# One context expert tile of the first layer moved into norm and projection of the second layer's latents

## The chip, the cores and the metric

One Trainium2 chip, and the kernel runs on one of its cores. The metric is device time in microseconds (us); before the change it is 4780.65 us, the median of 3 runs from 4780.35 to 4783.63. Engines are named as the profile names them: PE (TensorE) with PEld (its weight loads), DVE (VectorE), ACT (ScalarE), POOL (GpSimd), SP (SyncE, which only issues DMAs).

## What is computed

A backbone of two layers over 512 latent tokens and 256 context tokens of width 1024, all in fp32. A layer does, for latents `x` and context `xc`:

```
h  = rms(x,  norm1) * (1 + sc1)  + sh1          # rows of a modulation vector per stream
hc = rms(xc, norm1) * (1 + csc1) + csh1
p, pc = h @ w_in, hc @ w_in                     # 2832 columns: qkv 1536 | z 512 | a, b 16 | FNet 256 | conv 512
o, oc = gated DeltaNet scans; latents start from the context's final states
x  = x  + gt1 * mix(p, o);    x  = x  + gt2 * peer(rms(x, norm2) ...)
xc = xc + cgt1 * mix(pc, oc); xc = xc + cgt2 * peer(rms(xc, norm2) ...)    # not in the last layer
```

`peer` picks 128 experts for each token (8 heads, 16 each of 16384) and computes `sum_k gw_k * gelu(u_k . h) * v_k`. The last layer's context is needed only for its keys, values and gates, which feed the scan's start states.

## The kernel before

Tokens are worked in six tiles of 128 rows: tiles 0 and 1 are context, 2 to 5 latents. Every layer runs a row of phases, each one block with an instruction stream per engine and a barrier of all engines at its end (`phase`, L79): `norm_in`, `projection`, `branches`, `gdn_tiles`, `gdn_scan`, `mix_out`, `peer`. The order inside a phase is the order in which the streams are written; engines meet only by semaphores.

`norm_in` (L194) loads the tiles' rows and the modulation rows, squares on ACT, scales and shifts on DVE, turns each tile on PE (L297) and copies it to `hT` on ACT (L253). `projection` (L306) goes over 18 chunks of 128 columns. SP keeps three chunks of weights loaded (L354); PE multiplies a chunk with the 512 latent columns (L366) and, where `whole(c)` says so, with the 256 context columns (L369); ACT evacuates it (L417), DVE convolves it over three taps (L504 to L509), ACT applies Silu (L422) and for the q and k chunks Square (L430), whose column sums PE makes (L379, L380). Between them DVE works the 62 taps of the conv module (L489). Then come the token tiles with the z columns (L390, L392), the context's 16 columns alone (L395), ACT's Silu (L459), and the inverse lengths, spread by PE (L406, L407) and applied by DVE (L523). `branches` (L541) does FNet, the conv module's norm, and the gates' arithmetic on tiny tiles (L614 to L632).

`peer` (L1684) is a loop over tiles and their 128 slots. For a slot POOL issues an indirect gather of 128 rows of 8 KB, u and v of one expert for each token, 1 MB in all, into a ring of eight (L1784). DVE takes the dot of u and h (L1798), ACT makes Gelu (L1880), the weight (L1883) and a diagonal matrix of the coefficients (L1888), and PE adds diagonal times v into two PSUM banks (L1943). A row buffer is free when PE's sum of its slot is done. Scoring and picking of the next tile's experts (`Scoring`) is cut into pieces that stand between the slots; beside a layer's last tile there is nothing to score. After a tile's last slot DVE adds the gated sum to the rows (L1808, L1813) and SP stores them.

In the first layer `peer` takes tiles 0 to 5 in this order, so the last is a latent tile; the second layer's `norm_in` begins when its rows are stored.

## Time and profile before

| | us |
|---|---|
| median of the runs | 4780.65 |
| the profiled execution: span | 4787.0 |
| PE busy | 3932.4 (82%) |
| DVE busy | 2902.6 (61%) |
| ACT busy | 1637.4 (34%) |
| POOL busy | 1607.5 (34%) |
| DMA, mean rate over the span | 313 GB/s |

A busy time is the time in which the engine has an instruction in work. A matmul in fp32 shows as two records of PE, each with its own weight load.
### The profile page before, as it was taken

Reading aid. Unit: us, or ns where it says so; the run is one execution under the profiler, and the core shown is the slowest. Engines: PE = TensorE matmul, PEld = TensorE weight load, DVE = VectorE, ACT = ScalarE, POOL = GpSimd, SP = SyncE. Lnnn points to the kernel's source line nnn. Section 1 sums busy time; section 2 is a strip of 40 time slices with the busy share of each in tenths; the row PEclk is TensorE's granted clock in tenths of the full one; section 3 lists DMA queues with packets and bytes.
Section 4 is the critical chain, followed back from the end, with each engine's and each line's share of the span. In section 5 each row is a group of like instructions: output and inputs, shape, how many; then the busy total and the mean of one; then the engine's idle time right before and its main releaser. Section 6 shows DMA issues by size and latency. Waiting matters only on the chain. (4 is left out here: it accounts for less than half of the span.)

```text
span 4787.0 us, 54866 instructions
## 1 busy us (share of the span) xinstructions
PE 3932.4 (82%) x19040; PEld 2008.1 (42%) x19040; DVE 2902.6 (61%) x5969; ACT 1637.4 (34%) x5129; POOL 1607.5 (34%) x1485
## 2 busy tenths in 40 slices
PE   5998887897887888888877769897689788788777
PEld 2566754342443433433422225586434244343222
DVE  2734456686685775866864436244658667678544
ACT  1112331433333334334333322233133433434333
POOL 0003320443444444443443300153044444444332
PEclk7999998999999999999999989898899999999999
DMA  6111282999999999999999941002299999999998
GB/s 246 45 47 57 80 297 91 421 421 416 421 418 421 411 420 419 409 421 418 414 421 421 419 176 49 23 3 91 90 420 421 421 421 416 421 415 417 421 421 342
DMA packets 260726, 1498.69 MB, mean 313 GB/s; under 512 B 24320, under 2 KB 62592, under 8 KB 90080
## 3 DMA queue, kind: packets, MB, share of 16 engines
q0 software_dynamic: 184320, 1342.26, 67.6%
q1 hardware_dynamic: 76128, 152.92, 8.8%
q8 instruction: 151, 2.47, 0.2%
q14 instruction: 127, 1.04, 0.1%
HBM read 1484.50 MB, written 10.58 MB: 312 GB/s over the span
## 5 line engine op out<-in xcount | busy, mean ns | idle before, releaser
L1943 PE MATMUL ps<-peeb,pediag 128*128 128x512 f32 x5120 | 2460.6, 614 | 637.3 <-ACT pediag L1888 623.0
L1798 DVE CUSTOM_DVE_ANT_0 pedot<-peeb,hc 128x1024 f32<-128x1024 f32 x1280 | 1568.3, 1225 | 1048.8 <-DMA peeb<-in_experts_dram,eid 1025.7
L1784 POOL DMA_INDIRECT peeb<-in_experts_dram,eid x1280 | 1365.3, 1067 | 2175.9 <-PE ps L1943 1827.1
L1943 PEld LDWEIGHTS ps<-peeb,pediag 128*128 128x128 f32 x5120 | 899.4, 191 | 2090.2 <-ACT pediag L1888 1376.8
L1880 ACT ACTIVATE pege<-peact 128x1 f32<-128x1 f32 x1280 | 258.4, 202 | 1637.2 <-DVE peact L1798 1636.8
L1888 ACT ACTIVATE pediag<-cst,pege 128x128 f32<-128x128 f32 x1280 | 513.7, 401 | 41.9
L1883 ACT ACTIVATE pege<-pege,gw 128x1 f32<-128x1 f32 x1280 | 376.7, 294 | 41.6
L1344 PEld LDWEIGHTS ps<-qkvT,arena 128*128 128x128 f32 x2048 | 253.5, 195 | 64.1 <-issue 64.1
L366 PE MATMUL ps<-hT,pjw 128*128 128x512 f32 x576 | 257.1, 601 | 15.3 <-DMA pjw<-in_w_in_dram 15.3
L1344 PE MATMUL ps<-qkvT,arena 128*128 128x128 f32 x2048 | 253.1, 277 | 0.0
L1009 POOL TENSOR_TENSOR hT<-cst,gate 128x512 f32<-128x512 f32 x12 | 12.6, 1053 | 562.8 <-SPq L778 562.7
L366 PEld LDWEIGHTS ps<-hT,pjw 128*128 128x128 f32 x576 | 109.2, 192 | 150.0 <-issue 132.8
L1543 PE MATMUL ps<-w_out,hT 128*128 128x512 f32 x320 | 144.6, 607 | 5.5 <-DMA w_out<-in_w_out_dram 5.5
L988 DVE TENSOR_TENSOR gdX<-gdX,ps 128x512 f32<-128x512 f32 (+1 forms) x120 | 75.3, 633 | 114.5 <-PE ps L866 98.5
L1048 POOL TENSOR_TENSOR hT<-hT,cst 128x512 f32<-128x512 f32 x72 | 91.9, 1278 | 155.9 <-PE ps L853 87.3
L1315 ACT ACTIVATE peq<-ps 128x128 f32<-128x128 f32 x128 | 35.5, 277 | 267.2 <-PE ps L1344 267.2
L1798 DVE DVE_READ_ACCUMULATOR2_ANT peact<- 128x1 f32 x1280 | 104.9, 82 | 0.0
L853 PE MATMUL ps<-gdX,hT 64*64 64x64 f32 x1920 | 78.9, 228 | 27.0 <-DVE gdX L988 21.6
L504 DVE TENSOR_SCALAR arena<-arena,prm 128x768 f32<-128x768 f32 (+1 forms) x24 | 14.3, 598 | 138.8 <-ACT arena L417 138.5
L369 PE MATMUL ps<-hT,pjw 128*128 128x256 f32 x416 | 94.0, 379 | 0.0
L1543 PEld LDWEIGHTS ps<-w_out,hT 128*128 128x128 f32 x320 | 61.1, 196 | 77.3 <-issue 77.3
L489 DVE SCALAR_TENSOR_TENSOR acc<-pjlat,prm,acc 128x512 f32<-128x512 f32 x120 | 90.1, 751 | 3.6
(295 smaller groups left out, 3393.2 us busy)
## 6 DMA issues: line engine op xcount, KB each, us to landing
arena<-in_w_mod_dram SPq DMA_DIRECT2D x24, 1024.0 KB, 14.4
peeb<-in_experts_dram,eid POOLq DMA_INDIRECT x1280, 15.2
pjw<-in_w_in_dram SPq DMA_DIRECT2D x36, 512.0 KB, 3.8
arena<-in_peer_wq_dram SPq DMA_DIRECT2D x8, 2048.0 KB, 16.5
scmw<-in_w_mod_dram SPq DMA_DIRECT2D x12, 1024.0 KB, 7.2
qkvT<-x_rows SPq DMA_DIRECT2D x18, 512.0 KB, 7.8
w_out<-in_w_out_dram SPq DMA_DIRECT2D x4, 2048.0 KB, 11.1
hT<-in_w_mod_dram SPq DMA_DIRECT2D x6, 1024.0 KB, 7.5
```

Of the source, the lines that this page charges most:

```text
L366: last = nc.tensor.matmul(ps[:, b, 0:SEQ], w[:, c % RING, k, :], hT[:, k, CTX:T], start=k == 0, stop=k == KD - 1)
L369: last = nc.tensor.matmul(ps[:, b + 1, 0:CTX], w[:, c % RING, k, :], hT[:, k, 0:CTX], start=k == 0, stop=k == KD - 1)
L489: link(nc.vector.scalar_tensor_tensor(out=out, in0=src, scalar=tap, in1=out, op0=ALU.mult, op1=ALU.add))
L1048: nc.gpsimd.tensor_tensor(blk[:, n % 2], ra[:, t % 2], mask(f"B{n}"), ALU.mult).then_inc(block_ready, 1)
L1344: last = self.nc.tensor.matmul(self.kit.ps[:, 4 + q % 2, 0:P], self.kit.wq[:, i, q * P:(q + 1) * P], self.hT[:, i, :], start=i == 0, stop= ...
L1543: last = nc.tensor.matmul(ps[:, q % 2, :], mixT[:, k, t * P:(t + 1) * P], w[:, k, half * 512:(half + 1) * 512], start=k == 0, stop=k == KD ...
L1784: nc.gpsimd.indirect_dma_start(eb[:, g % RING, :], None, table, bass.IndirectOffsetOnAxis(eid[:, j % 2, k:k + 1], 0)).then_inc(e_in[g % RI ...
L1798: nc.vector.tensor_tensor_reduce(out=dot_out[:], in0=eb[:, g % RING, 0:D], in1=hc[:, j % 2, :], scale=1.0, scalar=0.0, op0=ALU.mult, op1=A ...
L1880: nc.scalar.activation(ge[:, g % 2, 0:1], act_v[:, j % 2, k:k + 1], ACT.Gelu_apprx_tanh).then_inc(gelu_ready, 1)
L1883: nc.scalar.activation(ge[:, g % 2, 1:2], ge[:, g % 2, 0:1], ACT.Copy, scale=gw[:, j % 2, k:k + 1]).then_inc(weighed, 1)
L1888: nc.scalar.activation(diag[:, g % DIAGS, :], ident, ACT.Copy, scale=ge[:, g % 2, 1:2]).then_inc(diag_ready, 1)
L1943: last = nc.tensor.matmul(ps[:, half, :], diag[:, g % DIAGS, :], eb[:, g % RING, D + half * 512:D + (half + 1) * 512], start=k == 0, stop= ...
```

## The change

The order of tiles is now latents first, then context: 2, 3, 4, 5, 0, 1 in the first layer. Its `peer` works five of them; tile 1 is only scored there (its experts `kit.eid`, weights `kit.gw` and rows `kit.hc` stay), and all of its 128 slots are worked in the second layer, by a `HeldTile` whose pieces stand inside `norm_in` and the new `projection_latents`. Norm and projection there take the latents alone: four tiles, 512 columns. The held tile's slots: POOL gathers into a ring of six rows; DVE dots, ACT makes Gelu, weight and diagonal (three diagonals in turn), PE sums in PSUM banks 1 and 3. Eight slots stand in the norm, six in each of the 18 chunks, three in each of four token tiles. DVE works six slots in each of the first six chunks and lets the convolutions lag by six chunks. After `branches` a new phase `context_in` finishes the tile (gate, residual), norms both context tiles, and projects their keys, values and gates. The phases' own changes follow the shorter arrays.

```diff
-def norm_in(nc, kit, L, hT, qkvT):
+def norm_in(nc, kit, L, tiles, hT, spare, held=None):
...
                 nc.scalar.activation(ss[:, 2, :], ss[:, 1, :], ACT.Sqrt).then_inc(root_ready, 1)
-                for t in range(NT):
+                if held:
+                    held.act(act, 4)
+                for t in range(n):
                     act.wait_ge(turned, t + 1)
-                    b = 2 * (t % 2)
+                    b = B0 + 2 * (t % 2)
                     nc.scalar.activation(hT[:, :, t * P:(t + 1) * P],
                                          ps[:, b:b + 2, :].rearrange("p b (k n) -> p (b k) n", n=P),
                                          ACT.Copy).then_inc(hT_ready, 1)
+                    if held:
+                        held.act(act, 1)
...
+                if held:
+                    held.pe(pe, 4)
+                for t in range(n):
...
                     last.then_inc(turned, 1)
+                    if held:
+                        held.pe(pe, 1)
...
+                def _(pool):
+                    held.gathers(pool, HELD_IN_NORM + HELD_RING)
+
+HELD_RING = 6
+HELD_DIAGS = 3
+HELD_IN_NORM = 8
+HELD_A_CHUNK = 6
+
+class HeldTile:
...
+        self.on_dve = [False for g in range(SLOTS)]
...
+    def gathers(self, pool, upto):
+
+        for g in range(self.issued, min(upto, SLOTS)):
+            if g >= HELD_RING:
+                self.free(pool, g - HELD_RING)
+            self.nc.gpsimd.indirect_dma_start(
+                self.rows[g % HELD_RING], None, self.table,
+                bass.IndirectOffsetOnAxis(self.eid[:, g:g + 1], 0)).then_inc(self.e_in[g % HELD_RING], 16)
...
+    def dve(self, dve, n):
+
+        for g in range(self.dots, self.dots + n):
+            row = self.rows[g % HELD_RING][:, 0:D]
+            dve.wait_ge(self.e_in[g % HELD_RING], 16 * (g // HELD_RING + 1))
+            self.nc.vector.tensor_tensor_reduce(out=row, in0=row, in1=self.h, scale=1.0, scalar=0.0, op0=ALU.mult,
+                                                op1=ALU.add, accum_out=self.act_v[:, g:g + 1]).then_inc(self.dotted, 1)
...
+    def act(self, act, n):
+
+        for g in range(self.scaled, self.scaled + n):
+            act.wait_ge(self.dotted, g + 1)
+            self.nc.scalar.activation(self.ge[:, g:g + 1], self.act_v[:, g:g + 1], ACT.Gelu_apprx_tanh
+                                      ).then_inc(self.gelu_ready, 1)
...
+                if i >= HELD_DIAGS:
+                    act.wait_ge(self.summed, i - HELD_DIAGS + 1)
+                self.nc.scalar.activation(self.diag[:, i % HELD_DIAGS, :], self.kit.c("ident"), ACT.Copy,
+                                          scale=self.coef[:, g:g + 1]).then_inc(self.diag_ready, 1)
...
+    def pe(self, pe, n):
+
+        for g in range(self.sums, self.sums + n):
+            if not self.on_dve[g]:
+                i = self.n_pe[g]
+                pe.wait_ge(self.diag_ready, i + 1)
+                for half, b in enumerate(self.BANKS):
+                    last = self.nc.tensor.matmul(self.kit.ps[:, b, :], self.diag[:, i % HELD_DIAGS, :],
+                                                 self.rows[g % HELD_RING][:, D + half * 512:D + (half + 1) * 512],
+                                                 start=i == 0, stop=i == self.n_pe[SLOTS] - 1)
+                last.then_inc(self.summed, 1)
+
+def projection_latents(nc, kit, L, hT, qkvT, zs, ab, fT, acc, held):
...
+                for c in range(NF):
+                    pe.wait_ge(w_in[c % RING], 16 * (c // RING + 1))
+                    if c >= 2:
+                        pe.wait_ge(proj_read, c - 1)
+                    b = 2 * (c % 2)
+                    for k in range(KD):
+                        last = nc.tensor.matmul(ps[:, b, :], w[:, c % RING, k, :], hT[:, k, :],
+                                                start=k == 0, stop=k == KD - 1)
+                        if k == KD - 1:
+                            last.then_inc(proj_ready, 1)
+                        if k not in (1, 4):
+                            held.pe(pe, 1)
+                    q = c - LAG - 1
+                    if 0 <= q < NU:
...
+                        nc.tensor.matmul(ps[0:NU, 4, :], one, sq[:, q % 2, :], start=q == 0, stop=q == NU - 1
+                                         ).then_inc(sum_ready, 1)
...
+                    for k in range(KD):
+                        tok = hT[:, k, t * P:(t + 1) * P]
...
+                        if k in (2, 5, 7):
+                            held.pe(pe, 1)
...
+                for c in range(NF):
+                    held.act(act, HELD_A_CHUNK)
+                    n = c - NCV
+                    if n < 0:
+                        evacuate(c, (aT if c < 2 else gT)[:, c % 2, :], ACT.Copy if c < 2 else ACT.Sigmoid)
+                    elif n < NQKV:
+                        if n >= 2:
+                            act.wait_ge(y_ready, n - 1)
+                        evacuate(c, pT[:, n % 2, :], ACT.Copy)
+                    else:
+                        evacuate(c, fT[:, n - NQKV, :], ACT.Copy)
+                    n = c - LAG
+                    if 0 <= n < NQKV:
+                        silu(n)
+                    if 0 <= n < NU:
+                        square(n)
...
+                for c in range(NF):
+                    n = c - LAG
+                    if n < 0:
+                        held.dve(dve, HELD_A_CHUNK)
...
+                        continue
...
+                    held.dve(dve, 1)
+                    dve.wait_ge(proj_read, NCV + n + 1)
...
+                    for i, m in enumerate(range(n * TAPS_EACH, (n + 1) * TAPS_EACH)):
+                        if i in (0, 2, 3, 5):
+                            held.dve(dve, 1)
+                        if m < 2 * CONV_K:
+                            tap_rows(m // CONV_K, m % CONV_K)
+
+def context_in(nc, kit, L, qkvT, ab, gate, yacc):
...
+                link(nc.vector.tensor_tensor(wide(moved), wide(gate_c), ps[:, 1:4:2, :], ALU.mult))
+                dve.wait_ge(x_in, 16)
+                nc.vector.tensor_tensor(xb[:, 1, :], xb[:, 1, :], moved, ALU.add).then_inc(x_ready, 1)
...
+                for c in range(NK):
+                    conv(c)
+                dve.wait_ge(ab_ready, NC)
+                gates(nc, dve, link, v, ab[:, 0:NC, :], gate[:, 0:NC, :], alog, dt, arg_ready, exp_ready, e_alog,
+                      alog_in)
+                dve.wait_ge(len_ready, 1)
+                nc.vector.reciprocal(root[:], root[:]).then_inc(inverse_ready, 1)
...
+                for c in range(NK):
+                    pe.wait_ge(w_in[c], 16)
...
+                    for k in range(KD):
+                        last = nc.tensor.matmul(ps[:, c % 2, 0:CTX], w[:, c, k, :], hT[:, k, :],
+                                                start=k == 0, stop=k == KD - 1)
...
+            order = list(range(NC, NT)) + ([] if last else list(range(NC)))
...
+                        held = HeldTile(nc, kit, L - 1, NT - 1, sems, rows, yacc[:],
+                                        sw("parts", [P, (3 + HELD_DIAGS) * SLOTS])[:])
+                        h_lat = sw("hlat", [P, KD, SEQ])
+                        norm_in(nc, kit, L, list(range(NC, NT)), h_lat, flat, held)
+                        projection_latents(nc, kit, L, h_lat, qkvT, zs, ab, fT, acc, held)
+                    hT = sl("hT", [P, KD, T])
                     branches(nc, kit, L, first, fT, acc, hT, ab, gate)
+                    context_in(nc, kit, L, qkvT, ab, gate, yacc[:])
...
-                mix_out(nc, kit, L, list(range(first, NT)), o, hT, qkvT, zs, w_out)
+                mix_out(nc, kit, L, order, o, hT, qkvT, zs, first, w_out)
                 lay.close()
-                peer(nc, kit, L, first, qkvT)
+                peer(nc, kit, L, order, len(order) if last else len(order) - 1, qkvT)
```

## Rows read from the trace of the kernel before

**Rows 1.** Windows by stage: stretch, length, busy of PE, PEld, DVE, ACT, POOL, clock, DMA, GB/s

```profile
2466.00:2789.00 323.00, 252.12 (x510) 86.18 (x508) 158.79 (x256) 114.08 (x381) 112.72 (x120) 1.00 0.97 401
2793.00:2831.00 38.00, 10.65 (x48) 8.42 (x48) 17.42 (x16) 14.53 (x20) 0.00 (x0) 0.54 0.40 152
2831.00:3001.00 170.00, 165.87 (x451) 81.56 (x451) 87.74 (x125) 32.02 (x51) 3.41 (x8) 0.98 0.24 69
3001.00:3049.50 48.50, 47.12 (x191) 34.75 (x190) 8.15 (x16) 5.17 (x16) 0.00 (x0) 0.93 0.00 0
```

**Rows 2.** Timeline: two residuals, the second layer's row load, scaling, first chunk, branches

```profile
2463.46 1.22 DVE L1808 TENSOR_TENSOR pedot<-qkvT,ps 128x1024 f32<-128x1024 f32 x1 [0.59 <-PE ps L1943]
...
2786.74 1.22 DVE L1808 TENSOR_TENSOR pedot<-qkvT,ps 128x1024 f32<-128x1024 f32 x1 [3.07 <-PE ps L1943]
...
2792.89 0.40 SPq L221 DMA_DIRECT2D qkvT<-x_rows  x1
...
2809.83 2.48 DVE L262 SCALAR_TENSOR_TENSOR n1sc<-n1sc,qkvT 128x1024 f32<-128x1024 f32 x2 [20.61 <-DMA n1sh<-mod_rows]
...
2835.13 49.98 PE L366 MATMUL ps<-hT,pjw 128*128 128x512 f32 x112 [5.56 <-DMA pjw<-in_w_in_dram]
...
3049.57 1.95 PE L688 MATMUL ps<-acc,cst 128*128 128x512 f32 x4 [1.45 <-PEq L91]
```

**Rows 3.** Chain of waits: five slots' matmuls back to back

```profile
3986.23 8.59 PE ps L1943 x20
```

**Rows 4.** Timeline: one slot in the first layer's last tile

```profile
2752.72 1.23 DVE L1798 CUSTOM_DVE_ANT_0 pedot<-peeb,hc 128x1024 f32<-128x1024 f32 x1 [1.25 <-DMA peeb<-in_experts_dram,eid]
...
2753.99 0.20 ACT L1880 ACTIVATE pege<-peact 128x1 f32<-128x1 f32 x1 [1.52 <-DVE peact L1798]
...
2755.00 1.98 PE L1943 MATMUL ps<-peeb,pediag 128*128 128x512 f32 x4 [0.50 <-ACT pediag L1888]
...
2757.26 0.94 POOL L1784 DMA_INDIRECT peeb<-in_experts_dram,eid  x1 [1.55 <-PE ps L1943]
```

**Rows 5.** Timeline of PE: a sum of squares, a chunk's latent and context parts

```profile
2905.40 1.03 PE L379 MATMUL ps<-arena 128*8 128x512 f32 x2
...
2976.73 7.03 PE L366 MATMUL ps<-hT,pjw 128*128 128x512 f32 x16
2983.60 3.62 PE L369 MATMUL ps<-hT,pjw 128*128 128x256 f32 x16
```

**Rows 6.** Groups by line in the projection: busy us, mean ns of one, idle before

```profile
L519 DVE RECIPROCAL arena<-arena 8x768 f32<-8x768 f32 x1 | 4.9, 4942 | 3.3 <-ACT arena L437 3.3
L422 ACT ACTIVATE qkvT<-arena 128x512 f32<-128x512 f32 x4 | 2.5, 626 | 0.0
...
L422 ACT ACT_TABLE_LOAD x1 | 1.3, 1283 | 0.0
```

**Rows 7.** Timeline of ACT: a table load in the expert loop

```profile
849.11 1.28 ACT L1305 ACT_TABLE_LOAD   x1
...
850.40 0.20 ACT L1305 ACTIVATE pess<-pess 128x1 f32<-128x1 f32 x1
```

**Rows 8.** Timeline of PE: first and last but one turning of a tile, norm

```profile
2815.62 1.97 PE L297 MATMUL ps<-cst,n1h 128*128 128x128 f32 x8 [28.91 <-DVE n1h L276]
...
2825.44 1.10 PE L297 MATMUL ps<-cst,n1h 128*128 128x128 f32 x8 [0.49 <-DVE n1h L276]
```

**Rows 9.** Timeline of DVE: first and last operation of the gates

```profile
3054.73 0.21 DVE L614 TENSOR_TENSOR cfv<-ab,cfdt 128x48 f32<-128x48 f32 x1 [2.48 <-DMA cfdt<-in_dt_bias_dram]
...
3062.86 0.21 DVE L632 SCALAR_TENSOR_TENSOR gate<-cfv,cfalog 128x48 f32<-128x48 f32 x1
```

**Rows 10.** Timeline: the first gather of the run and its dot

```profile
818.03 1.12 POOL L1784 DMA_INDIRECT peeb<-in_experts_dram,eid  x1 [159.30 <-POOLq L91]
...
825.98 1.22 DVE L1798 CUSTOM_DVE_ANT_0 pedot<-peeb,hc 128x1024 f32<-128x1024 f32 x1 [9.45 <-DMA peeb<-in_experts_dram,eid]
```

**Rows 11.** DMA issues from 2700 to 2790: size, median us to landing

```profile
peeb<-in_experts_dram,eid POOLq DMA_INDIRECT x28, 15.3
```

More of the change, by code:

```diff
@@ L191, in _ @@
                                             ).then_inc(row_ready, 1)
-def norm_in(nc, kit, L, hT, qkvT):
+def norm_in(nc, kit, L, tiles, hT, spare, held=None):
+    n = len(tiles)
+    t0 = tiles[0]
+    streams = sorted({int(t >= NC) for t in tiles})
+    ns = len(streams)
+    B0 = 4 if held else 0
     with ExitStack() as mem, phase(nc, kit, "rows_in", "x_in", "scale_ready", "ss_ready", "ms_ready",
@@ L290, in add_piece @@
                     mod_products(nc, kit, 4, piece(k), k).then_inc(mod_prod, 1)
-                for t in range(NT):
+                if held:
+                    held.pe(pe, 4)
+                for t in range(n):
                     pe.wait_ge(h_ready, t + 1)
@@ L546, in branches @@
     RING = 5
+    lo = 0 if first == 0 else CTX
     segs = [(CTX, SEQ, 4, 0), (0, CTX, 2, 1)]
@@ L1442, in mix_out @@
     BETWEEN = {2 * q - 4: q for q in range(EARLY, HALVES)}
-    first = tiles[0]
     n_tiles = len(tiles)
-    s0 = int(first >= NC)
+    s0 = int(tiles[0] >= NC)
+    turns = [i for i in range(1, n_tiles) if (tiles[i] >= NC) != (tiles[i - 1] >= NC)]
     with ExitStack() as mem, phase(nc, kit, "gates_in", "x0", "x1", "sum_sq", "root_sq", "y_ready",
@@ L1640, in add @@
                         dve.wait_ge(x_in[i % 2], 16 * (i // 2 + 1))
-                        dve.wait_ge(gates_in, 32 if s0 == 0 and tiles[i] >= NC else 16)
+                        dve.wait_ge(gates_in, 16 + 16 * sum(i >= n for n in turns))
                     dve.wait_ge(prod_ready, q + 1)
@@ L1681, in _, with peer @@
                 sc.expert_number(0)
-def peer(nc, kit, L, first, qkvT):
-    tiles = list(range(first, NT))
-    N = len(tiles)
+def peer(nc, kit, L, tiles, here, qkvT):
+    N, M = len(tiles), here
     RING = 8
@@ L1755, in _ @@
                                  ).then_inc(last_in, 16)
-                for i in range(N + 1):
+                for i in range(M + 1):
                     if i >= 1:
@@ L1856, in piece @@
                         sc.expert_number(j)
-                for i in range(N + 1):
+                for i in range(M + 1):
                     for k in steps(i):
                         g = i * SLOTS + k
-                        if i < N:
+                        if i < M:
                             dot(g)
-                        if i + 1 < N:
+                        if i < M and i + 1 < N:
                             piece(i + 1, k)
@@ L1919, in last_root_of @@
                     nc.scalar.activation(ls[:, 2:3], ls[:, 1:2], ACT.Sqrt).then_inc(last_root, 1)
-                for i in range(N):
+                for i in range(M):
                     for k in range(SLOTS):
@@ L1988, in backbone @@
             kit.prm = kit.prms[:, L, :]
[L1989 to L1990 removed]
+            order = list(range(NC, NT)) + ([] if last else list(range(NC)))
+            with ExitStack() as held_rows, ExitStack() as lay:
+                qkvT = held_rows.enter_context(nc.sbuf_tensor(f"qkvT_{L}", [P, NQKV, T], FP32))
+                flat = qkvT[:, :, :].rearrange("p c n -> p (c n)")
                 sl = lambda n, s: lay.enter_context(nc.sbuf_tensor(f"{n}_{L}", s, FP32))
[L1992 to L1993 removed]
+                if not last:
+                    hT = sl("hT", [P, KD, T])
+                zs = sl("zs", [P, NT - first, GW])
@@ L1994, in backbone @@
                 ab = sl("ab", [P, NT, 4 * H])
                 gate = sl("gate", [P, NT, 4 * H])
-                norm_in(nc, kit, L, hT, qkvT)
-                with ExitStack() as cv:
-                    sc = lambda n, s: cv.enter_context(nc.sbuf_tensor(f"{n}_{L}", s, FP32))
-                    fT, acc = sc("fT", [P, 2, T]), sc("acc", [P, 2, T])
-                    projection(nc, kit, L, first, hT, qkvT, zs, ab, fT, acc)
+                if not last:
+                    norm_in(nc, kit, L, list(range(NT)), hT, flat)
+                    with ExitStack() as cv:
+                        sc = lambda n, s: cv.enter_context(nc.sbuf_tensor(f"{n}_{L}", s, FP32))
+                        fT, acc = sc("fT", [P, 2, T]), sc("acc", [P, 2, T])
+                        projection(nc, kit, L, first, hT, qkvT, zs, ab, fT, acc)
+                        branches(nc, kit, L, first, fT, acc, hT, ab, gate)
+                else:
+                    yacc = sl("yacc", [P, D])
+                    two = lambda at: kit.arena[:, at:at + 2 * SEQ].rearrange("p (c n) -> p c n", c=2)
+                    fT, acc = two(PL_FT), two(PL_FT + 2 * SEQ)
+                    with ExitStack() as win, phase(nc, kit, *["r%d" % r for r in range(HELD_RING)], *HELD_SEMS,
+                                                   gathers=HELD_RING) as sems:
+                        sw = lambda n, s: win.enter_context(nc.sbuf_tensor(f"{n}_{L}", s, FP32))
+                        ring = sw("ring", [P, 4, 2 * D])
+                        rows = [ring[:, i, :] for i in range(4)]
+                        rows += [kit.arena[:, PL_FREE + i * 2 * D:PL_FREE + (i + 1) * 2 * D] for i in range(2)]
+                        held = HeldTile(nc, kit, L - 1, NT - 1, sems, rows, yacc[:],
[3 more added lines that the diff above has]
+                        projection_latents(nc, kit, L, h_lat, qkvT, zs, ab, fT, acc, held)
+                    hT = sl("hT", [P, KD, T])
```

520 lines of the change are left out of this document (446 added, 74 removed).

## Prediction

> **What bounds the kernel now.** I read the windows by stage first [rows 1]: the last tile of the first expert loop takes 323 us at a DMA share of 0.97 and 401 GB/s, with PE busy for 252 and DVE for 159 us, so the gathers bound it; norm and projection of the second layer take 257 us at shares of 0.40, 0.24 and 0.00, with PE busy for nearly all of the projection. The reader is to see two stretches with opposite limits. Then the marks in time [rows 2]: from the residual of the fifth tile (2463.46) to that of the sixth (2786.74) are 323.3 us, from the load of the rows (2792.89) to the branches' first matmul (3049.57) are 256.7 us, and 42.2 us of these pass before the projection's first matmul.
>
> The profiled execution has a span of 4787.0 us, 6.35 above the median of the runs, 4780.65. I make the sum as a difference and take it off the median. About 0.2%, 10 us, is what a measurement of this kernel can tell from no change.
>
> **Removed: 323.3 us.** The sixth tile (now a context tile, as the order is latents first) leaves the loop, and it is the tile with no scoring beside it [rows 2]. Scoring of the held tile still stands beside the fifth. Putting latents first costs nothing that I can find: the same tiles, one change of modulation rows, in both orders.
>
> **The window, engine by engine.** All 128 slots go into norm (8), the 18 chunks (108) and the 4 token tiles (12). PE does for a slot two matmuls, four records: 20 records in 8.59 us [rows 3] is 1.72 us a slot with nothing between; in the gather-bound loop, with a wait each, it is up to 1.98 [rows 4]. I take 1.82, near the lower end, since the slots alternate with ready work but each has a semaphore wait and a switch. A chunk's latent matmuls take 6.87 us (2976.73 to 2983.60); the context's 3.6 behind them go; each of 8 sums of squares keeps its 512-wide half, two records, which I take at 0.86 us like two others, and loses the 256-wide one [rows 5]. So the chunks cost PE 18 x 6.87 + 8 x 0.86 + 108 x 1.82 = 124 + 7 + 197 = **328 us**. The token tiles: 48.5 us now [rows 1], less some 7 for the context's 16 columns and the 256-wide spreads, plus 12 x 1.82 = 22, is **63 us**. Not the bound: DVE, 96 us of projection work now, context included [rows 1], plus 128 x 1.3 = 166 (1.27 from the dot's start until ACT has it [rows 4]), 262 of over 400; DMA, 128 gathers at 2.5 us (323.3/128) and the rows and weights as now, which by their shares fill some 56 us, 380.
>
> **ScalarE's tables.** This is the one new wait that I find on the path. ACT works six slots, evacuates the chunk, and from the seventh chunk on does a Silu and a Square; the next slot then needs Gelu. In the projection Silu has its own table load of 1.28 us [rows 6]; in the expert loop, where a Sqrt stands between Gelus, the work starts right behind the load [rows 7]. Whether Silu could share a table with Gelu no row shows. If not, between the end of a chunk's matmuls and the next slot's diagonal ACT needs the evacuation, the Silu and the Square, 0.6 each at 512 elements (the Silu's 0.63 [rows 6]), two loads of 1.28 and 1.0 from the slot's Gelu to its matmul [rows 4], 5.4 us. PE has the chunk's last slot, one sum and the next chunk's first matmul pair, 1.82 + 0.86 + 0.86 = 3.5 us. So PE stands still some 1.9 us (2.1 without sum and Square); 12 chunks make 24 us, two Sigmoids and the Sqrt some 5: **29 us**. Below: 0, if one table holds both. Above: 12 x 2.6 + 5 = 36, if the last slot isn't ready. Behind PE's waiting matmul stands the next chunk, and behind that SP, which loads a chunk's weights when an earlier chunk is done; with two chunks loaded ahead SP has time. POOL fills its pads before it issues gathers again in the projection; that costs nothing as long as the six rows landed by then feed PE for 11 us.
>
> The Trainium skill ("ScalarE: Activation LUTs", table sets and what a load costs) asks that activations be batched by set, and puts each switch at 2.66 us with the engine's draining; by it the sum would be 12 x 2 x 1.38 = 33 us more. The trace doesn't show the second half of that price: what follows the load at 849.11 starts 1.29 later [rows 7].
>
> **Norm: 58 us to its end, 63 to the first chunk.** It is 38 and 42 now. The rows share the DMA engines with six gathers, so scaling, which now starts at 17 (2809.83), starts some 3 us later; four slots stand before the transposes; then each of four tiles is a serial ring: transposes 1.1, ACT's copy 1.0, the slot's coefficient 1.0, its matmuls 1.82, some 0.3 of semaphores, 5.2 us. PE comes out of standing still: its transposes took 1.97 until 2825 and 1.10 then, with a granted clock of 0.54 over the stage [rows 1, 8], so the first slots cost double. 26 + 10 + 21 = 57, and 1 for the barrier. Bounds: 45 (clock up at once, copies hidden) and 70 (at 1.2 GHz throughout). First weights land behind gathers, 5 us for the 4 of now.
>
> The window is then 63 + 328 + 29 + 63 + 2 (two phases' ends, an estimate) = 485 us for 256.7: **+228 us**.
>
> **Context stage: +75 us**, wholly serial, between branches and scan. Its pieces: row loads 10 (3 MB, where 5.5 MB took 17 [rows 2]); gated add, squares, root and scaling of two tiles 11; last transposes and copy 3; the 16-column matmuls 2; eight 256-wide chunks at 3.6 us [rows 5] with sums and a cold start 34; last convolution 2; the gates, which took 8.1 us from first to last operation (3054.73 to 3062.86 [rows 9]) and now stand beside nothing, 8; Sqrt with its table, a reciprocal of 256 elements (4.94 us for 768 [rows 6], so 1.7) and spreads 4; barrier 1. Bounds 62 and 92: the eight weight loads of 0.5 MB may be late, the gates a little shorter with 16 elements. The branches keep their time: their gates are beside other work.
>
> **Sum:** -323 + 228 + 75 = -20, **4761 us**, 0.4% faster. Small beside its terms, so the rivals weigh much.
>
> **Rivals.**
> 1. *Tables shared, PE smooth.* Silu costs no load and the slot costs 1.72. For: PE ran 20 records at that pace [rows 3]. Against: Silu has its load in the projection [rows 6]. -26 and -11: **4724 us**. 0.20.
> 2. *The ring of six decides; the other side.* A row buffer comes back only after PE has summed its slot. From the dot's start at 2752.72 to POOL's issue behind it at 2757.26 are 4.5 us [rows 4]; to that comes the landing. A gather into quiet queues had landed 7.95 us after its issue (818.03 to 825.98 [rows 10]), in the full loop it takes 15.3 [rows 11]. A chunk gives six slots 18.7 us, 20.6 with the table stall. Work standing ahead on DVE and ACT adds some 2.5, so at 8 to 10 us of landing there is slack of 4 to 5, and over 13.6 the ring decides. At 15.3 a chunk takes 22.3 us, 1.7 more, 31 in all: **4792 us**, slower by 0.24%; with waits of 4 on the way, 4819. For: weights and gathers together fill 80% of the DMA's time in a chunk, six buffers stand where the loop has eight, DVE takes its slots in order with taps between. Against: with PE the slower one, only some four gathers are in flight, which keeps landings short. 0.24.
> 3. *A table switch costs ACT as long again after the load.* From rows: 2 x 1.28 more in 12 chunks, 31 us, **4792 us**. Against: the 1.29 us above [rows 7]. 0.03. It is the rule of the Trainium skill cited above.
> 4. *PE's clock falls in the window*, its level of 1.2 GHz through the 18 chunks, 300 us more: **5061 us**. Against: with PE idle a fifth of the time the last tile was granted 1.00, the 2.4 GHz level [rows 1], and here it is idle a tenth. 0.01.
> That the change doesn't do what it says I can exclude from the code: `on_dve` is False for all 128, so all sums are TensorE's, and the counts of slots come to 128.
>
> **How the numbers follow.** The forecast's own case has 0.52, rival 1 0.20, rival 2 0.24, the other two 0.04. Within the forecast's case norm, context and slot price can move the sum by +-30 (4730 to 4792): of its 0.52, 0.36 is faster by over 0.2% (under 4771), 0.10 within, 0.06 slower. Rival 1 is faster whole, 0.20. Rival 2: 0.03 faster with all else good, 0.06 within, 0.15 slower. The others are slower, 0.04. Sums: faster 0.59, same 0.16, slower 0.25. The range takes in rival 1 and most of rival 2: 4705 to 4815. The likeliest case's own range is 4730 to 4792.
>
> **What would show it.** Step by step: the first expert loop ends 323 us sooner; in the window PE is busy for over nine tenths of the chunks and the idle time before the slots' matmuls ends with ACT's diagonal, once a chunk, about 2 us, with two table loads each from the seventh on (some 38 in the window); gathers land in 8 to 11 us; the first chunk starts at 63 us, the branches at 485; the context stage takes 75. Wrong would be: waits of DVE on gathers that pass to PE (rival 2), no load between Gelu and Silu (rival 1), a DMA share over 0.9 in the chunks, or a context stage over 92 us.

## The result and the profile after

The changed kernel takes **4773.97 us** (median of 11 runs, 4770.37 to 4776.46); the kernel before, run again beside it, takes 4787.07 us (11 runs, 4780.35 to 4789.42). The ratio is **0.9974, 95% interval 0.9965 to 0.9983**: faster, by 13 us. The forecast was faster by 20 us. The 4761 us stood on a median of three runs, 4780.65; the later runs of the same kernel have their median 6 us higher, so the difference is what the steps are held against. The profiled execution has a span of 4768.3 us, 18.7 below that of before.

The windows by stage of the changed kernel: stretch, length, busy time (instructions) of PE, PEld, DVE, ACT and POOL, then the granted clock, the DMA share and GB/s.

```profile
2462.00:2529.00 67.00, 24.23 (x64) 11.79 (x64) 20.67 (x27) 17.87 (x39) 13.75 (x14) 0.65 0.72 274
2529.00:2884.00 355.00, 327.67 (x737) 138.21 (x738) 204.84 (x330) 147.45 (x388) 125.55 (x113) 0.98 0.94 345
2884.00:2951.00 67.00, 62.63 (x193) 38.48 (x191) 19.09 (x27) 26.37 (x60) 7.39 (x7) 0.92 0.38 131
2951.00:2984.00 33.00, 25.67 (x56) 12.34 (x56) 14.22 (x31) 13.55 (x23) 0.00 (x0) 0.84 0.23 80
2984.00:3064.00 80.00, 48.11 (x193) 39.01 (x193) 28.35 (x69) 21.31 (x40) 0.28 (x4) 0.70 0.34 93
```

They are norm, chunks, token tiles, branches and the new context stage. The reader is to see the chunks: PE busy for 328 of 355 us, and the DMA engines, which stood at 0.24 there before [rows 1], at a share of 0.94. Norm is the stretch where nothing is full: PE busy for a third, at a clock of 0.65.

The marks in time, from several timelines: start, duration, engine, line, operation, and in brackets the idle time before it with what ended it.

```profile
2462.14 0.40 SPq L225 DMA_DIRECT2D qkvT<-x_rows  x1
...
2522.75 0.94 POOL L372 DMA_INDIRECT ring<-in_experts_dram,eid  x1 [5.25 <-PE ps L436]
...
2529.34 2.02 SPq L721 DMA_DIRECT2D plw<-in_w_in_dram  x3
...
2533.26 2.08 PE L733 MATMUL ps<-hlat,plw 128*128 128x512 f32 x2 [10.78 <-DMA plw<-in_w_in_dram]
...
2951.10 0.34 SPq L1156 DMA_DIRECT2D cfalog<-in_a_log_dram  x1
...
2984.36 0.34 SPq L962 DMA_DIRECT2D arena<-mod_rows  x1
```

| stretch | before | after | difference |
|---|---|---|---|
| start to the first expert loop | 817.24 | 810.96 | -6.3 |
| five tiles | 1646.2 | 1645.05 | -1.1 |
| the last tile | 323.3 | none | -323.3 |
| row load to the branches' first load | 256.64 | 488.96 | +232.3 |
| branches' first load to the scan's first matmul | 33.7 | 112.9 | +79.2 |
| all that follows | | | +0.5 |

The sum is -18.7, as the spans differ. The first line comes about in the first layer's projection, code that the change doesn't touch: its end, the branches' first load, is at 343.59 us before and at 336.50 after, and the window of 300 to 340 us, of before and then of after, shows the place:

```profile
300.00:340.00 40.00, 40.00 (x137) 29.15 (x137) 6.10 (x12) 2.21 (x9) 0.00 (x0) 0.84 0.00 0
```

```profile
300.00:340.00 40.00, 38.59 (x154) 28.20 (x152) 7.83 (x15) 4.22 (x13) 0.00 (x0) 1.00 0.00 1
```

The granted clock was 0.84 and is 1.00 in the same code. So 12.4 us of the difference of spans are the change's, which agrees with the 13 of the medians; the six are of these two executions.

One chunk on PE in the changed kernel, its timeline:

```profile
2700.88 1.12 PE L733 MATMUL ps<-hlat,plw 128*128 128x512 f32 x2
2703.90 1.98 PE L436 MATMUL ps<-ring,parts 128*128 128x512 f32 x4 [1.90 <-ACT parts L425]
...
2707.44 1.88 PE L436 MATMUL ps<-ring,parts 128*128 128x512 f32 x4
2709.16 1.02 PE L733 MATMUL ps<-hlat,plw 128*128 128x512 f32 x2
...
2720.41 1.03 PE L745 MATMUL ps<-arena 128*8 128x512 f32 x2
2721.36 1.13 PE L733 MATMUL ps<-hlat,plw 128*128 128x512 f32 x2
```

A slot between ready work takes 1.72 us (2707.44 to 2709.16), a chunk 20.48 (2700.88 to 2721.36), and the one wait in it is 1.90 us for ACT's diagonal. What ACT does meanwhile, the end of the same chunk:

```profile
2718.86 0.60 ACT L776 ACTIVATE arena<-ps 128x512 f32<-128x512 f32 x1 [6.46 <-PE ps L733]
2719.47 1.28 ACT L780 ACT_TABLE_LOAD   x1
2720.77 0.63 ACT L780 ACTIVATE qkvT<-arena 128x512 f32<-128x512 f32 x1
2721.43 0.63 ACT L786 ACTIVATE arena<-qkvT 128x512 f32<-128x512 f32 x1
2722.08 1.28 ACT L415 ACT_TABLE_LOAD   x1
2723.37 0.20 ACT L415 ACTIVATE parts<-parts 128x1 f32<-128x1 f32 x1
```

ACT had idled for 6.46 us before the evacuation, and then does evacuation, Silu, Square and two table loads (the rows ACT_TABLE_LOAD, in which it fetches the tables of another function) in a row; PE comes to wait for the diagonal behind them. The first work behind the load at 2722.08 starts 1.29 later.

### The profile page after: what moved, and what is told of

Same layout as the page of the kernel before. It is cut to its first block and busy times, and to the rows that moved or that the text cites. A ratio compares the mean times of both kernels' runs of the same rounds, so it can differ in the third digit from the quotient of the medians.

```text
span 4768.3 us, 54930 instructions
## 1 busy us (share of the span) xinstructions
PE 3909.3 (82%) x19024; PEld 2015.8 (42%) x19024; DVE 2901.9 (61%) x6007; ACT 1684.1 (35%) x5185; POOL 1628.5 (34%) x1486
## 3 DMA queue, kind: packets, MB, share of 16 engines
q14 instruction: 129, 1.05, 0.1%
## 5 line engine op out<-in xcount | busy, mean ns | idle before, releaser
L2501 PE MATMUL ps<-peeb,pediag 128*128 128x512 f32 x4608 | 2206.8, 613 | 569.1 <-ACT pediag L2446 556.3
L2356 DVE CUSTOM_DVE_ANT_0 pedot<-peeb,hc 128x1024 f32<-128x1024 f32 x1152 | 1411.9, 1226 | 885.1 <-DMA peeb<-in_experts_dram,eid 861.9
L2342 POOL DMA_INDIRECT peeb<-in_experts_dram,eid x1152 | 1242.8, 1079 | 1975.7 <-PE ps L2501 1632.0
L2501 PEld LDWEIGHTS ps<-peeb,pediag 128*128 128x128 f32 x4608 | 812.5, 191 | 1857.8 <-ACT pediag L2446 1208.2
L436 PE MATMUL ps<-ring,parts 128*128 128x512 f32 x344 | 172.3, 627 | 63.9 <-ACT parts L425 63.9
L386 DVE CUSTOM_DVE_ANT_0 ring<-ring,hc 128x1024 f32<-128x1024 f32 x86 | 105.0, 1226 | 134.4 <-DMA ring<-in_experts_dram,eid 134.1
L372 POOL DMA_INDIRECT ring<-in_experts_dram,eid x86 | 98.5, 1145 | 246.8 <-PE ps L436 216.1
L733 PE MATMUL ps<-hlat,plw 128*128 128x512 f32 x288 | 143.2, 599 | 10.8 <-DMA plw<-in_w_in_dram 10.8
L503 PE MATMUL ps<-hT,pjw 128*128 128x512 f32 x288 | 129.6, 604 | 9.7 <-DMA pjw<-in_w_in_dram 9.7
L436 PEld LDWEIGHTS ps<-ring,parts 128*128 128x128 f32 x344 | 66.6, 198 | 151.6 <-ACT parts L425 77.8
## 6 DMA issues: line engine op xcount, KB each, us to landing
plw<-in_w_in_dram SPq DMA_DIRECT2D x18, 512.0 KB, 10.7
```

Source lines behind the costliest of these rows:

```text
L386: self.nc.vector.tensor_tensor_reduce(out=row, in0=row, in1=self.h, scale=1.0, scalar=0.0, op0=ALU.mult, op1=ALU.add, accum_out=self.act_v ...
L436: last = self.nc.tensor.matmul(self.kit.ps[:, b, :], self.diag[:, i % HELD_DIAGS, :], self.rows[g % HELD_RING][:, D + half * 512:D + (half ...
L503: last = nc.tensor.matmul(ps[:, b, 0:SEQ], w[:, c % RING, k, :], hT[:, k, CTX:T], start=k == 0, stop=k == KD - 1)
L733: last = nc.tensor.matmul(ps[:, b, :], w[:, c % RING, k, :], hT[:, k, :], start=k == 0, stop=k == KD - 1)
L2342: nc.gpsimd.indirect_dma_start(eb[:, g % RING, :], None, table, bass.IndirectOffsetOnAxis(eid[:, j % 2, k:k + 1], 0)).then_inc(e_in[g % RI ...
L2356: nc.vector.tensor_tensor_reduce(out=dot_out[:], in0=eb[:, g % RING, 0:D], in1=hc[:, j % 2, :], scale=1.0, scalar=0.0, op0=ALU.mult, op1=A ...
```

## The experiments

Each edit is made to the changed kernel, but for e12, which is made to e8. e1 to e4 ran on one chip, e6 to e9 on a second, e5, e10 and e11 on a third, e12 on a fourth, each time beside the kernel before. The changed kernel was run again on the third (e11_again); on the others the ratios to the kernel before carry the comparison, or the marks of the traces.

**e1_silu_mid: Silu and Square between the third and fourth slot.**

```
-    held.act(act, HELD_A_CHUNK)
+    held.act(act, 3)
+    n = c - LAG
+    (silu(n) and square(n) as before)
+    held.act(act, HELD_A_CHUNK - 3)
     (evacuation)
```

> Silu and Square of a chunk stand between its third and fourth held slot on ACT, no longer behind the evacuation; nothing is left out. Theory A (PE's idle time ahead of the first held slot of a chunk is ACT's block of Silu, Square and two table loads, 1.90 us in eight chunks and 1.2 to 2.5 in four more): the waits of PE for the diagonal go to about 0 in the chunks, the span falls by 20 to 23 us against the changed kernel, the same number of table loads stays. Rival R (the gathers' ring of six decides a chunk): the idle time moves to another slot and the span stays within 5 us.

Measured: 4742.49 us, ratio 0.9909 (0.9894 to 0.9924), 31 us under the changed kernel. The same chunk boundary on PE in its timeline:

```profile
2692.40 1.88 PE L436 MATMUL ps<-ring,parts 128*128 128x512 f32 x4
2694.21 1.02 PE L745 MATMUL ps<-arena 128*8 128x512 f32 x2
2695.16 1.12 PE L733 MATMUL ps<-hlat,plw 128*128 128x512 f32 x2
2696.13 1.88 PE L436 MATMUL ps<-ring,parts 128*128 128x512 f32 x4
...
2712.53 1.03 PE L745 MATMUL ps<-arena 128*8 128x512 f32 x2
```

No wait stands ahead of the slot, and the chunk takes 18.32 us (2694.21 to 2712.53). As many table loads are left (37 in the window where there were 36), but they lie where ACT waited for scores anyway: it is their place that cost, not their number. The waits of PE for diagonals between the first chunk and the branches go from 25.6 to 1.3 us, 24 less, and the time from the row load to the branches shrinks by 31.7 (457.3 for 488.96), where 20 to 23 had been expected. The rest is that a standstill costs more than its length: 2.16 us of a chunk for an idle time of 1.90, and behind three of the longer ones (2.33, 2.51 and 3.05 us) the next slot ran slow, as this row of the changed kernel shows, with 3.63 us for the four records that take 1.98 above.

```profile
2865.74 3.63 PE L436 MATMUL ps<-ring,parts 128*128 128x512 f32 x4 [2.33 <-ACT parts L425]
```

Length alone doesn't decide: behind 2.39 us at 2845.97 the slot took 1.98 again.

**e4_gelu: no table change at the twelve Silus.** It computes Gelu in place of Silu there, another function.

```
-    ... qkvT[:, c, CTX:T], yT[:, c % 2, :], ACT.Silu)
+    ... qkvT[:, c, CTX:T], yT[:, c % 2, :], ACT.Gelu_apprx_tanh)
```

> The 12 Silus of the second layer's q, k and v chunks are Gelus, so that part of the computation is another function; the instructions keep place and size, only the table loads around them go (24 of them). Theory A: PE's waits go in all chunks from the seventh, the span falls by 20 to 23 us, as with the Silu moved. If the loads cost nothing, as in the rival where one table holds both, the span stays.

Measured: 4740.52 us, 0.9904 (0.9888 to 0.9919), window 458.1. Of table loads at L415 and L780, where the changed kernel has 17 and 12, its window has this group alone (the 4 at L811, 2 at L776 and 1 at L806 stand in both):

```profile
L415 ACT ACT_TABLE_LOAD x6 | 7.7, 1283 | 0.1
```

Twenty-three loads fewer give what their moving gave. Both results say that the table loads on the way to the diagonal were the wait; no second cause of that size is left in it.

**e2_one_less and e3_norm_order: the norm.** e2 issues 13 gathers in norm in place of 14. e3 gives ACT the slot's coefficient ahead of the copy of the turned tile.

```
e2: -    held.gathers(pool, HELD_IN_NORM + HELD_RING)
    +    held.gathers(pool, HELD_IN_NORM + HELD_RING - 1)
e3: +    held.act(act, 1)
         act.wait_ge(turned, t + 1)
         (copy of the turned tile)
    -    held.act(act, 1)
```

> POOL issues 13 instead of 14 gathers in the norm; the fourteenth is the first of the projection. Nothing is left out. Theory B (the barrier at the norm's end waits until POOL is through with its last gather, 5.7 us after its issue at 2522.75): the projection's first weight load comes 5 to 6 us earlier after the last held slot of the norm, the span falls by about 6 us. Rival: the 5.7 us are something else of the phase's end, and the load stays where it is, span within 2 us.

> In the norm ACT makes a held slot's coefficient before it copies the turned tile, no longer behind the copy. Nothing is left out. Theory C (each of the norm's four tiles is a ring of turning, copy, coefficient and sum, and PE's 1.97 us ahead of a slot is copy and coefficient): the waits of 1.97 us go, the norm ends some 8 us earlier (6 if PE's clock stays low), the span falls by 6 to 8 us. Rival: DVE's scaling takes over as the bound at 3.8 us a tile, and 3 us are won.

Measured: e2 4768.12 us, 0.9956 (0.9942 to 0.9970); row load to first weight load 61.25 us for 67.20. e3 4764.20 us, 0.9950 (0.9936 to 0.9964); 58.17 us. The norm's turns (transposes of a tile, then a held slot) on PE, first in the changed kernel and then in e3:

```profile
2502.08 1.98 PE L436 MATMUL ps<-arena,parts 128*128 128x512 f32 x4 [1.97 <-ACT parts L425]
2503.90 1.04 PE L318 MATMUL ps<-cst,n1h 128*128 128x128 f32 x8
2506.90 3.20 PE L436 MATMUL ps<-arena,parts 128*128 128x512 f32 x4 [1.97 <-ACT parts L425]
2509.89 1.55 PE L318 MATMUL ps<-cst,n1h 128*128 128x128 f32 x8
2513.41 2.88 PE L436 MATMUL ps<-ring,parts 128*128 128x512 f32 x4 [1.96 <-ACT parts L425]
```

```profile
2505.76 1.04 PE L318 MATMUL ps<-cst,n1h 128*128 128x128 f32 x8
2506.63 1.88 PE L436 MATMUL ps<-ring,parts 128*128 128x512 f32 x4
2508.35 1.04 PE L318 MATMUL ps<-cst,n1h 128*128 128x128 f32 x8
2509.99 1.98 PE L436 MATMUL ps<-ring,parts 128*128 128x512 f32 x4 [0.60 <-ACT parts L425]
```

In the changed kernel PE waits 1.97 us in each turn. The first turn shown takes 4.82 us (2502.08 to 2506.90) with its pieces at full pace; the next, and the one behind it, take 6.51, as the pieces run slow, slot 3.20 for 1.98 and turning 1.55 for 1.04, at a granted clock of 0.75 from 2506 to 2523 where it was 1.00 from 2500 to 2506. With the wait gone a turn takes 2.6 and the pieces run at full pace. The norm's last slot ends 48.4 us behind the row load for 60.3, 12 sooner, and yet the next phase comes only 9 sooner: the last gather, issued at 2512.24, now lands 8.3 us later, 8.6 us behind PE's last work, and the next phase starts behind the landing (see e12 and the last section).

**e9_not_held: the split of the projection alone.** All six tiles go through the expert loop; no slots in norm and projection, and the context stage adds no residual.

```
-    norm_in(nc, kit, L, list(range(NC, NT)), h_lat, flat, held)
-    projection_latents(..., held)
+    norm_in(nc, kit, L, list(range(NC, NT)), h_lat, flat)
+    projection_latents(..., NoTile())
-    peer(nc, kit, L, order, len(order) if last else len(order) - 1, qkvT)
+    peer(nc, kit, L, order, len(order), qkvT)
```

> The split alone: latents first, norm and projection of the latents, the context stage after the branches, but all six tiles are worked in the first layer's expert loop and no slot stands in the window. Nothing of the computation is left out. By my sum: 323 us come back to the expert loop, the window takes 33 + 4 + 18 x 6.87 + 7 + 41 = 209 us for 256.6 of before, the context stage stays 79 less the 1 to 3 us of gate and residual; so about 30 us over the kernel before, 4815. Rival: the latents' window without the slots is no shorter than 230 us since DVE's lag of six chunks leaves convolutions to the end; then 4835 or more, and the held slots are cheaper than their 280 us look.

Measured: 4811.49 us, 1.0059 (1.0045 to 1.0073), slower than the kernel before by 28.6 us. Its row load to the branches' first load is 204.8 us (before: 256.6), 51.8 less, and some 79 stand in the new context stage, measured with the held tile's gate and residual in it: +27. Holding the tile then brings -323.3 and +284.2 (488.96 - 204.8), which is -39. So the change is a gain of 39 us that pays a price of 27 for the latents to come first.

**e6_ring4 and e10_ring3: fewer buffers, the rival of the ring.**

```
-    HELD_RING = 6
+    HELD_RING = 4     (e6; 3 in e10)
```

> The held tile's ring has four rows, no longer six (12 gathers in the norm). Nothing is left out. Theory A (PE and ACT's block decide, a gather lands in 7.8 us and comes back in some 15): four rows give 13.7 us at the chunk's pace of 20.5 us for six, so the ring just begins to decide: chunks of 21 to 23 us, span 10 to 40 us above the changed kernel, PE's waits now ahead of most slots. Rival R (the ring of six decided already): a third fewer rows makes each chunk a half longer, some 31 us, span 150 us and more above.

> Three rows in the held tile's ring. Nothing is left out. With four rows the time rose by 4 us only, so my round trip of 14.8 us was too long; from the landing of 7.8 us and 4.5 us for dot, coefficient, sum and issue it is 12.3 us. Three rows at that trip give 4.1 us a slot, 24.6 us a chunk for 20.5 of now: some 18 x 5 = 90 us more, 4860. If even three rows cost under 20 us, the round trip is under 10 us.

Measured: e6 4778.05 us, 0.9988 (0.9979 to 0.9997), 4 us over the changed kernel by the medians, 7 by the ratios, less than the 10 to 40 expected. e10 4833.57 us, 1.0112 (1.0090 to 1.0135), 59 us over the changed kernel on the same chip, where some 90 were expected. DMA issues in the chunks: tile, queue, count, KB, median us to landing. First the changed kernel, then e10:

```profile
plw<-in_w_in_dram SPq DMA_DIRECT2D x18, 512.0 KB, 10.7
...
ring<-in_experts_dram,eid POOLq DMA_INDIRECT x71, 7.8
```

```profile
plw<-in_w_in_dram SPq DMA_DIRECT2D x15, 512.0 KB, 7.2
...
ring<-in_experts_dram,eid POOLq DMA_INDIRECT x107, 6.2
```

With three rows the chunks take 406.3 us from first to last latent matmul (2539.9 to 2946.2) for 348.4. ACT's evacuations stand 22.8 us apart in the mean, which is 3.8 a gather, so a buffer's round trip is 3 x 3.8 = 11.4 us, of which 6.2 is landing. At six rows and a landing of 7.8 it would be some 13 (an estimate), and six buffers give it 20.5, and 17.2 in the shortest chunks. The ring decides at three, hardly at four, and is far from deciding at six.

**e5_half: half of the sums.** One of the two matmuls of each held slot; half of the held tile's expert output is left out.

```
-    for half, b in enumerate(self.BANKS):
+    for half, b in enumerate(self.BANKS[:1]):
```

> Each held slot is summed in one of its two halves, so half of the held tile's output is left out; gathers, dots and coefficients stay. Theory A (PE's time decides the window): each slot loses two records, 0.86 us, 128 of them 110 us, as long as nothing else takes over; a chunk falls from 20.5 to 15.3 us, under the 16.7 us of its six gathers and weights, so DMA takes over and the window loses some 80 to 95 us; gathers then land in over 10 us. Rival R (ring or gathers decide now): under 20 us are won.

Measured: 4714.31 us, 0.9858 (0.9841 to 0.9874), 60 us less than the changed kernel on the same chip, where 80 to 95 were expected; PE has 128 x 0.86 = 110 us less to do. From 2540 to 2850 PE waits 44.4 us for diagonals and 11.6 for weights. One row of either kind from its timeline, and the windows of the chunks of e1 and of e5:

```profile
2701.63 2.08 PE L733 MATMUL ps<-hlat,plw 128*128 128x512 f32 x2 [7.44 <-DMA plw<-in_w_in_dram]
...
2721.42 2.07 PE L436 MATMUL ps<-ring,parts 128*128 128x512 f32 x2 [2.76 <-ACT parts L425]
```

```profile
2532.00:2857.00 325.00, 319.80 (x735) 137.25 (x736) 202.82 (x328) 151.96 (x391) 127.49 (x113) 0.99 0.99 376
```

```profile
2526.00:2839.00 313.00, 260.25 (x522) 103.43 (x523) 197.96 (x318) 150.35 (x388) 125.08 (x107) 0.90 1.00 385
```

PE was the bound of the chunks, since less work on it took time off. But the next bound is close: with PE idle for a sixth of the 313 us the DMA share is 1.00 and weights come late. e1, with all of PE's work and hardly a stall, is at 325 with a DMA share of 0.99. So after the stall is gone, PE and the DMA engines are both full, within 4%. That 313 is a floor is argued from the share; ACT's table loads still stand in e5, and no run takes them out as well.

**e11_again: the changed kernel once more.**

> The changed kernel once more, as the anchor of this chip: 4774, 9 to 17 us under the kernel before.

Measured: 4774.67 us, 0.9975 (0.9965 to 0.9984).

**e7_best and e8_context: the parts together.** e7 is e1, e2 and e3. e8 adds that Sqrt and reciprocal of the lengths stand between the seventh and the eighth context chunk, not behind the gates.

```
+    if c == NK - 2:                      (in the loops of ACT and DVE)
+        (Sqrt on ACT; reciprocal on DVE)
-    (the same behind the last chunk's gates)
```

> The three moves together: Silu and Square in the middle of the held slots, 13 gathers in the norm, coefficient ahead of the copy. Nothing is left out. If they are independent: 31 + 6 + 10 = 47 us under the changed kernel, about 4727. If the norm's two overlap (the last sum comes earlier, and POOL's last gather with it) some 42.

> The same and, in the context stage, Sqrt and reciprocal of the lengths between the seventh and eighth chunk, no longer behind the gates, with the products by inverse length at the end. Nothing is left out. The stage's serial end (reciprocal 1.73, spread 1.3, products 3.0 behind the last gate operation) shrinks to 1.7: 4 us under the run before it, about 4723. If a table load and the wait on DVE hold the chunks up, 2.

Measured: e7 4734.91 us, 0.9892 (0.9877 to 0.9908), 39 us under the changed kernel where 42 to 47 were expected; e8 **4727.61 us, 0.9886** (0.9871 to 0.9901). By the ratios alone e8 can't be told from e7; the traces show the edit's effect. The spreads at the end of the context stage, in the changed kernel and in e8:

```profile
3058.97 3.78 PE L1108 MATMUL ps<-ciroot,cispread 4*128 4x256 f32 x8 [11.72 <-DVE ciroot L1020]
```

```profile
3008.02 1.99 PE L1112 MATMUL ps<-ciroot,cispread 4*128 4x256 f32 x8 [0.88 <-DVE ciroot L1019]
```

The matmuls follow at once and take half the time. The last context matmul to the scan's first is 16.7 us in the changed kernel (3047.2 to 3063.96) and 12.3 in e8 (3007.1 to 3019.4). In e7 it is 16.7 too. That is 4.4 of the 7 us between the medians of e7 and e8; the rest is not placed.

**e12_fewer: two gathers fewer in norm.**

```
-    held.gathers(pool, HELD_IN_NORM + HELD_RING - 1)
+    held.gathers(pool, HELD_IN_NORM + HELD_RING - 3)
```

> The kernel of e8_context with two gathers fewer issued in norm (11 in place of 13; they are issued in the projection). Theory: the end of norm waits until POOL's last gather has landed. In the profiles of the change and of e2, e3 and e8 the next phase's first instruction comes 6.6, 6.9, 9.5 and 9.5 us after the last gather's issue, whose landings were some 5.5, 5.8, 8.8 and 8.2 us. With two fewer, the last is issued about 5.2 us sooner (2506.91 where it was 2512.09) and lands before TensorE's last sum of norm ends. Then the row load to the first weight load falls from 56.1 us to about 50.5, the first chunk starts about 5 us sooner, and the time falls by 5 us against e8_context, to a ratio of about 0.9876 to the kernel before. Rival: the end of norm is a fixed time behind TensorE's or POOL's last work for another reason, so the first weight load stays within 1 us of 56.1 and the time is the same. Second rival: the time gained comes back in the first chunk as waits of VectorE on rows, under 2 us gained in all.

Measured: 4726.28 us, 0.9872 (0.9852 to 0.9892); not to be told from e8. The norm did as the theory says, and more: its timeline of POOL,

```profile
2502.57 1.40 POOL L372 DMA_INDIRECT arena<-in_experts_dram,eid  x1 [1.66 <-PE ps L436]
2512.62 1.35 POOL L884 MEMSET pllat<- 128x1504 f32 x1 [8.65 <-POOLq L91]
```

and the first weight load at 2512.62, 49.9 us behind the row load for 56.1 in e8; the first chunk starts at 53.8 for 59.9. But the branches start 444.3 us behind the row load for 447.5: of 6.2 us, 3.1 are given back. One row of PE shows nearly all of it, a wait of 2.65 us for weights in mid window that e8 doesn't have, at a DMA share of 1.00:

```profile
2698.27 1.15 PE L733 MATMUL ps<-hlat,plw 128*128 128x512 f32 x2 [2.65 <-DMA plw<-in_w_in_dram]
```

So the second rival was half right: half of the gain came back, and as late weights. The first rival, a fixed time behind the last work of TensorE or POOL, is refuted by its own sign, as the first weight load moved by 6.2 us: behind PE's last work the next phase starts 1.7 us later here and 6.3 in e8. The version that beats both kernels is e8's, with or without this edit. The kernel has come to where the DMA engines take back part of what PE gains.

## Why the prediction was right in direction and wrong in size

The forecast of -20 became -12.4 in the profiled executions and -13 in the medians; against the 4780.65 us from which the forecast was counted, the changed kernel is 7 us faster, a third of it. The step that failed is the norm, put at 58 us to its end and measured at 67.2, above all its last term, 1 us for the barrier, where 6.9 passed while a gather landed. The second is the context stage's 16-column matmuls, 2 us for 6.85. By its own steps:

- **Removed, 323.3 us**, and the branches' unchanged time: as forecast. The five tiles lost 1.1.
- **Norm, 58 to its end and 63 to the first chunk: missed**, 67.2 and 71.1, 8 us too short, the largest error. The first slots began at 28.2 us for 26 and took 8.7 for 10. The four turns took 23.4 for 21: I gave slow matmuls to the first slots alone, while PE, with a wait of 1.97 in every turn, ran slow in the last three. And the end of norm was put at 1 us for the barrier, and is 6.9 us from the end of PE's last slot to the next phase: a gather issued late in a phase holds up its end. The barrier itself was not mis-sized: where no gather stands in the norm, the next phase starts 0.6 us behind ACT's last copy (0.63 in the kernel before, 0.59 in e9). These are its rows in the kernel before:

```profile
2829.61 1.02 ACT L253 ACTIVATE hT<-ps 128x1024 f32<-128x1024 f32 x1 [2.02 <-PE ps L297]
...
2831.26 2.05 SPq L354 DMA_DIRECT2D pjw<-in_w_in_dram  x3
```

  I had counted the moved gathers as bytes and as rows in stock, and not as something that the phase must wait for. The first weights took 3.9 us, where 5 was forecast.
- **The chunks and their stalls** were put at 357 with those of the tiles, and chunks and tiles together at 422: 417.9 was measured. In it errors cancel in part. A slot cost 1.72 us and not 1.82, 12 us less over the 120 of this stretch; restarts and slow slots behind the longer stalls, which I had not in the sum, cost some 8 (in e1 the window lost 31.7 us with 24 of waits). The stall itself was 1.90 for a forecast of 1.9, and the waits 25.6 for 29. That makes -7; some 3 us the other way are not placed.
- **Context, 75: 79.2 measured.** Row loads 11.7 for 10; the 16-column matmuls 6.85 us for 2, 32 records of 0.21 each, behind a stretch in which PE stood nearly still (no run shows why they take that long); chunks 34 and gates 8.2, as forecast.
- **The sum**: norm +8, context +4, chunks and tiles -4, five tiles -1 and what follows +0.5, which makes -20 into -12.5.

The rivals. *Tables shared* is refuted: loads stand at every Silu, and e1 and e4 show the stall to be theirs; only its slot price of 1.72 was right. *The ring decides* is refuted at six rows by e6 and e10; gathers landed in 7.8 us, not 15.3. But the sign that I named for it, a DMA share over 0.9 in the chunks, did show, at 0.94, without the rival being true: a share of busy time says how close the next bound is, not what decides now. *A switch that costs twice* is refuted: ACT works 1.29 us after a load starts. The Trainium skill ("ScalarE: Activation LUTs", what a table load costs) puts a switch at 2.66 us with the draining; the load row of 1.28 and the row behind it disagree, and the measurement decides. The rule of the Trainium skill to batch activations by set (same page, table sets) agrees with e4, where 23 loads fewer took 33 us off; e1 took as much off without one load fewer, so here the place of a load is what costs. *The clock falls* did not come in the chunks, granted 0.98.

## What to carry to other kernels

Moving work from a stretch that waits for memory into one that waits for TensorE saves less than the work's old time: 39 of 323 us here, of which the reordering it needs takes 27 back. Look at the order within each engine at the seams: two table loads and a copy ahead of a tiny coefficient cost some 40 us together (e1 31, e3 9), and went without any work less. Count what a phase's end waits for, late gathers included, and after each gain read the share of the next resource: at a DMA share of 0.99 half of e12's further gain was given back.

## What the runs showed of the hardware

**The end of a phase and the last gather.** In norm the next phase's first instruction follows the landing of POOL's last gather. The gather's own time from issue to landing, and the time from the same issue to the next phase:

| | landing | next phase | between them |
|---|---|---|---|
| changed kernel | 5.4 | 6.6 | 1.2 |
| e2 | 5.8 | 6.9 | 1.1 |
| e3 | 8.3 | 9.5 | 1.2 |
| e7 | 9.2 | 10.4 | 1.2 |
| e8 | 8.3 | 9.5 | 1.2 |
| e12 | 9.0 | 10.05 | 1.05 |

The same holds in e1, e4, e5, e6 and e10 (landings of 5.4 to 5.6, 1.0 to 1.2 between). PE's last slot, in contrast, ends from 1.0 (e2) to 9.8 us (e3) before the next phase. In e12 PE's last slot of norm ends at 2510.9, the gather lands at 2511.6 and the next phase starts at 2512.62, so there the two are nearly level. The barrier alone takes 0.6 us (the norm of the kernel before and of e9, without a gather). What in the end of a phase waits for the landing, no run shows.

**Standing still can cost pace.** An idle time of 1.90 in a busy stretch left the next slot at 1.98 us, seven times. One of 2.33 was followed by 3.63 and one of 3.05 by 3.54, but one of 2.39 by 1.98 again. The granted clock goes with it, in the windows with the 2.39 and with the 2.33:

```profile
2842.00:2852.00 10.00, 7.61 (x18) 3.15 (x17) 5.43 (x9) 7.08 (x18) 2.21 (x3) 1.00 0.87 303
2862.00:2873.00 11.00, 8.67 (x17) 3.49 (x16) 5.77 (x10) 6.38 (x18) 1.89 (x2) 0.84 0.79 293
```

In norm, where PE is busy for a third, 1.97 of waiting before each slot was followed by 1.98, 3.20, 2.88 and 2.56. In e3, with 0.60 to wait, it was 1.98. So the length of the idle time alone doesn't say whether the pace falls.

**Landing depends on the company.** The same gather of some 1 MB lands in 15.3 us in the full loop [rows 11], in 7.8 in the chunks and in 6.2 with three buffers, while the 0.5 MB of weights take 10.7, 7.2 with three buffers and 25.9 in e5 (from 2540 to 2850), where the DMA share is 1.00.
